# Second-layer attention with scores made twice in fp32r, keys on partitions, and sums from a [V, ones] product

## The diff under test

`attention` and the preparation block are replaced by one function, `turned_attention`, with one block for everything. Keys and queries are split in a high and a low fp32r part; the high operand stacks both on 128 partitions, and the rest operand holds the other part together with rows for slope or forget term and for the negated maxima. `queries_by_keys` makes the scores once with queries on partitions, only for the row maxima; these are turned by PE and copied by ACT into a row of the queries. `keys_by_queries` makes the scores again with keys on partitions, with maximum and mask in them, so that ACT's exponentials are at once the moving operand of the product with [V, ones], whose upper 64 rows hold the sums. The gates are spread over partitions by a product with a selection matrix. The two norms take their sums of squares over a product with ones, and the result stands already with channels on partitions. Compression weights load during the projection, and the compression has half as many products.

```diff
-        attention(nc, "nsa", sem, bank, ident, q_from(0, 1), [selected, compressed, window], 2, O, 0, slope)
-        attention(nc, "fox", sem, bank, ident, q_from(2, 2), [fox], 4, O, 4 * P, None,
-                  meanwhile=lambda sp: gemm.load_ahead(sp, block_pieces(ring, A["w_out_2"][0])))
...
+                   unrolled=True, width=width, meanwhile=load_small)
+        turned_attention(nc, A, bank, ident, vecT, T4, R2, slab, w1, w2, pe_rows, wf, bf, w_loaded, pe_loaded, f_loaded,
+                         hT, ring, gemm, tb)
         gemm.ahead = True
-
-        for name, at in (("gn_nsa", 0), ("gn_fox", 4)):
-            norm_to_cols(nc, name, sem, sb, bank, ident, O, VAT[name + "_2"], vecT, hT, at=at, width=4 * P, width_at=at * P)
...
+    NSA, ALL = HEADS, 2 * HEADS
+    SEL, WIN, CMP, FOX = range(4)
+    units_of = lambda H: (SEL, WIN, CMP) if H < NSA else (FOX,)
+    unit = lambda H, pos: 3 * H + pos if H < NSA else 3 * NSA + H - NSA
+    a_before = lambda H: 9 * H if H < NSA else 9 * NSA + 4 * (H - NSA)
+    s_before = lambda H, pos: 7 * H + 3 * pos if H < NSA else 7 * NSA + 3 * (H - NSA)
...
+    KSn, K2n = tb("nsa_keys_high", [P, 4, SEQ], F32R), tb("nsa_keys_rest", [P, 4, SEQ], F32R)
+    KSc, K2c = tb("cmp_keys_high", [P, 2, 32], F32R), tb("cmp_keys_rest", [P, 2, 32], F32R)
+    Vn, vC = tb("nsa_values", [P, TT, 4, P]), tb("cmp_values", [NCMP, 2, P])
+    QS, Q2 = tb("queries", [P, 2, SEQ], F32R), tb("queries_high", [P, 2, SEQ], F32R)
...
+    AB = lambda H, k: bank[k % 2 if H < NSA else (k + H) % 2]
+    OB, MB = bank[5:7], bank[7]
+    SB = lambda n: bank[2 + n % 3] if n < 7 * NSA else bank[2 + (n - 7 * NSA) % 2]
...
+            for i in range(2):
+                for l in range(CMP_STRIDE):
+                    mm = pe.matmul(bank[2 + i][:, 0:2 * NCMP], w1[:, i, l, :],
...
+            def queries_by_keys(H, pos):
...
+                for q in range(TT):
+                    n = at + q if pos != CMP or H >= NSA else at
+                    k = n - a_before(H)
+                    if k == 1 and H:
+                        pe.wait_ge(s["m_moved"], H)
+                    if k >= 2:
+                        pe.wait_ge(s["maxed"], n - 1)
+                    rows = slice(q * P, (q + 1) * P)
+                    if pos == CMP and H < NSA:
+                        out, keys = AB(H, k)[:, 32 * q:32 * q + 32], slice(0, 32)
+                    else:
+                        out, keys = AB(H, k)[:, 0:nk[q]], slice(0, nk[q])
+                    pe.matmul(out, QS[:, b, rows], high[:, keys], start=True, stop=False)
+                    mm = pe.matmul(out, Q2[0:96, b, rows], rest[0:96, keys], start=False, stop=True)
...
+            def turn_max(H):
+                n = len(units_of(H))
+                pe.wait_ge(s["maxed"], a_before(H + 1) if H + 1 < ALL else a_before(H) + 4)
+                for q in range(TT):
+                    mm = pe.transpose(AB(H, last_of(H))[0:n, q * P:(q + 1) * P], nm[:, H % 2, q, 0:n], ident[:, :])
+                mm.then_inc(s["m_turned"], 1)
...
+            def keys_by_queries(H, pos):
...
+                def tile(kt, out, last):
+                    keys, queries = slice(kt * P, (kt + 1) * P), slice(kt * P, SEQ)
+                    pe.matmul(out, high[:, keys], QS[:, b, queries], start=True, stop=False)
+                    pe.matmul(out, rest[0:rows, keys], Q2[0:rows, b, queries], start=False, stop=False)
+                    mm = pe.matmul(out[:, 0:P], identR[:, :], maskT[:, :], start=False, stop=True)
...
+                if pos == CMP and H < NSA:
+                    out = SB(n)[0:NCMP, :]
+                    pe.matmul(out, high[:, 0:NCMP], QS[:, b, :], start=True, stop=False)
+                    pe.matmul(out, rest[0:rows, 0:NCMP], Q2[0:rows, b, :], start=False, stop=False)
+                    pe.matmul(out, identR[0:NCMP, 0:NCMP], cmaskT, start=False, stop=True).then_inc(s["s_done"], 1)
+                    return
+                tile(0, SB(n)[:, :], True)
+                free(n + 1)
+                tile(1, SB(n + 1)[:, 0:384], False)
+                tile(3, SB(n + 1)[:, 384:512], True)
+                free(n + 2)
+                tile(2, SB(n + 2)[:, 0:256], True)
...
+            def values(H, pos, part=None):
...
+                if H < NSA:
+                    if U >= 1:
+                        pe.wait_ge(s["stored"], U)
+                    else:
+                        pe.wait_ge(s["gates_split"], 2)
+                    u = 3 * H + (1, 2, 0)[pos]
+                    pe.matmul(MB[0:HD, :], pick[:, u, :], GS[:, :], start=True, stop=True).then_inc(s["gate_wide"], 1)
+                if pos == CMP and H < NSA:
+                    pe.matmul(out[:, :], vC[:, H // 4, :], probs[0:NCMP, 0:SEQ], start=True, stop=True).then_inc(s["pv_done"], 1)
+                    return
+                v = (lambda kt: Vn[:, kt, 2 * pos + H // 4, :]) if H < NSA else (lambda kt: Vf[:, kt, H - NSA, :])
+                if part != 1:
+                    pe.matmul(out[:, :], v(0), probs[:, 0:512], start=True, stop=False)
+                    pe.matmul(out[:, P:], v(1), probs[:, 512:896], start=False, stop=False)
+                if part != 0:
+                    pe.matmul(out[:, 2 * P:], v(2), probs[:, 1024:1280], start=False, stop=False)
+                    pe.matmul(out[:, 3 * P:], v(3), probs[:, 896:1024], start=False, stop=True).then_inc(s["pv_done"], 1)
+            def sum_squares(n):
...
+                pe.matmul(SUM[:, :], ones[:, :], sqb[:, n % 2, :], start=n % 4 == 0, stop=n % 4 == 3).then_inc(s["summed"], 1)
...
+            for H in range(NSA):
+                keys_by_queries(H, SEL)
+                if H + 1 < NSA:
+                    queries_by_keys(H + 1, SEL)
...
+                keys_by_queries(H, WIN)
+                values(H, SEL)
+                if H + 1 < NSA:
+                    queries_by_keys(H + 1, WIN)
+                    queries_by_keys(H + 1, CMP)
+                keys_by_queries(H, CMP)
+                values(H, WIN)
+                turn_max(H + 1)
+                values(H, CMP)
+            for H in range(NSA, ALL):
+                keys_by_queries(H, 0)
+                if H + 1 < ALL:
+                    queries_by_keys(H + 1, 0)
+                if H > NSA:
+                    values(H - 1, 0, 0)
+                if H + 1 < ALL:
+                    turn_max(H + 1)
+                if H > NSA:
+                    values(H - 1, 0, 1)
+                    sum_squares(H - NSA - 1)
...
+                act.activation(probs[:, 0:512], SB(n)[:, :], ACT.Exp).then_inc(s["exp_done"], 1)
+                act.wait_ge(s["s_done"], n + 2)
+                act.activation(probs[:, 512:1024], SB(n + 1)[:, :], ACT.Exp).then_inc(s["exp_done"], 1)
+                act.wait_ge(s["s_done"], n + 3)
+                act.activation(probs[:, 1024:1280], SB(n + 2)[:, 0:256], ACT.Exp).then_inc(s["exp_done"], 1)
...
+                for q in range(TT):
+                    if at + q:
+                        dve.wait_ge(s["maxed"], at + q)
+                    dve.wait_ge(s["a_done"], at + q + 1)
+                    dve.tensor_tensor_reduce(junk[:, 0:nk[q]], AB(H, at + q - a_before(H))[:, 0:nk[q]], wide[:, SEQ - nk[q]:], 1.0, -3e38,
+                                             ALU.add, ALU.max, nm[:, H % 2, q, pos:pos + 1]).then_inc(s["maxed"], 1)
+            def store(H, pos):
+                U = unit(H, pos)
+                out, at = OB[U % 2], slice(H % 2 * HD, (H % 2 + 1) * HD)
+                dve.wait_ge(s["pv_done"], U + 1)
+                link(dve.reciprocal(w[:, :], out[HD:P, :]))
+                if H < NSA:
+                    dve.wait_ge(s["gate_wide"], U + 1)
+                    link(dve.tensor_tensor(w[:, :], w[:, :], MB[0:HD, :], ALU.mult))
+                if H < NSA and pos:
+                    dve.tensor_tensor(tmp[at, :], out[0:HD, :], w[:, :], ALU.mult).then_inc(s["stored"], 1)
+                    dve.wait_ge(s["stored"], U + 1)
+                    add = dve.tensor_tensor(acc(H), acc(H), tmp[at, :], ALU.add)
+                    if pos == CMP:
+                        add.then_inc(s["rows_done"], 1)
+                    else:
+                        link(add)
+                else:
+                    dve.tensor_tensor(acc(H), out[0:HD, :], w[:, :], ALU.mult).then_inc(s["stored"], 1)
+                    dve.wait_ge(s["stored"], U + 1)
...
+            for H in range(NSA):
+                maxima(H + 1, SEL if H + 1 < NSA else 0)
+                store(H, SEL)
+                if H + 1 < NSA:
+                    maxima(H + 1, WIN)
+                    maxima(H + 1, CMP)
+                fox_keys(H)
+                store(H, WIN)
+                store(H, CMP)
+                low_queries(H + 2)
...
+            for H in range(NSA, ALL):
+                if H + 1 < ALL:
+                    maxima(H + 1, 0)
+                if H > NSA:
+                    store(H - 1, 0)
```

(210 more changed lines are left out.)

451 lines of the change are left out of this document (441 added, 10 removed).

## The program it belongs to

```python
def masked_softmax(logits, mask):
    logits = jnp.where(mask, logits.astype(jnp.float32), NEG)
    m = jnp.max(logits, axis=-1, keepdims=True)
    e = jnp.exp(logits - m) * mask
    return e / jnp.maximum(jnp.sum(e, axis=-1, keepdims=True), 1e-30)

def nsa_attention(q, k_c, v_c, k_s, v_s, k_w, v_w, gate_logits, slopes):
    ...
    gates = jax.nn.sigmoid(gate_logits.reshape(B, T, G, R, 3))
        ...
        lc = jnp.einsum('bqgrd,bcgd->bqgrc', qb, k_c).astype(jnp.float32) * scale
        lc = lc - sl[None, None, :, :, None] * dist_c[None, :, None, None, :]
        p_c = masked_softmax(lc, mask_c)
        o_c = jnp.einsum('bqgrc,bcgd->bqgrd', p_c.astype(v_c.dtype), v_c)
        ...
        o = gb[..., 0:1] * o_c + gb[..., 1:2] * o_s + gb[..., 2:3] * o_w

def fox_attention(q, k, v, f_logit):
    ...
    c = jnp.cumsum(jax.nn.log_sigmoid(f_logit.astype(jnp.float32)), axis=1).transpose(0, 2, 1)
        ...
        l = jnp.einsum('bqhd,bshd->bhqs', qb, k).astype(jnp.float32) * scale
        l = l + (cb[..., None] - c[:, :, None, :])
        mask = (kpos[None, :] <= t[:, None])[None, None]
        pr = masked_softmax(l, mask)
        o = jnp.einsum('bhqs,bshd->bqhd', pr.astype(v.dtype), v)

def second_block(x, ...):
        ...
        kc = compress(k_c.reshape(B, T, G, Dh), w_cmp1_k[i], w_cmp2_k[i], pe_cmp_k[i])
        vc = compress(v_c.reshape(B, T, G, Dh), w_cmp1_v[i], w_cmp2_v[i], pe_cmp_v[i])
        o_nsa = nsa_attention(...)
        o_fox = fox_attention(...)
        mix = jnp.concatenate([rmsnorm_2(o_nsa, gn_nsa[i]), rmsnorm_2(o_fox, gn_fox[i])], axis=-1)
        h = h + mix @ w_out[i]
        h = h + moe(rmsnorm_2(h, ln2[i]), w_router[i], b_router[i], w_up[i], b_up[i], w_down[i], b_down[i])
```

## Baseline

| what | value |
|---|---|
| time, median of 3 runs | 3431.13 us (3424.13 to 3432.4) |
| profiled execution, its own time | 3426.37 us |
| its span | 3424.8 us |
| PE busy | 2992.6 us (87%) |
| PE weight loads busy | 2386.0 us (70%) |
| DVE busy | 1963.9 us (57%) |
| ACT busy | 1619.9 us (47%) |
| POOL busy | 303.7 us (9%) |
| last matmul of the second layer's input projection starts | 1407.94 us |

### One profiled run, no edit

One profiled execution on the slowest core, in us unless ns is written; L12 is line 12 of the kernel. 1 busy time (PEld: TensorE's weight loads), 2 busy tenths in 40 slices (PEclk: granted clock), 3 DMA queues, 4 the chain that ended last, 5 costly groups with the idle time before them and its releaser, 6 DMA issues. The chain is left out here.

```text
span 3424.8 us, 39141 instructions
## 1 busy us (share of the span) xinstructions
PE 2992.6 (87%) x12711; PEld 2386.0 (70%) x12711; DVE 1963.9 (57%) x2092; ACT 1619.9 (47%) x1820; POOL 303.7 (9%) x276
## 2 busy tenths in 40 slices
PE   6849688797799989699997559999999999999947
PEld 5538455585688868577876538888888888888825
DVE  2442333324342432233333449999999999999953
ACT  3332322322231321223343148888888888888722
POOL 0020000000000000000000121211212112112120
PEclk9979655798999999755568569999999999999968
DMA  4153000122122222300010159999999999999950
GB/s 156 62 194 143 0 0 0 49 99 74 49 99 99 99 74 88 51 1 0 0 50 1 42 226 384 388 372 389 377 382 388 375 384 377 382 387 378 370 207 25
DMA packets 172352, 618.20 MB, mean 181 GB/s; under 512 B 16950, under 2 KB 42184, under 8 KB 136304
## 3 DMA queue, kind: packets, MB, share of 16 engines
q1 hardware_dynamic: 152328, 554.20, 42.9%
q0 software_dynamic: 14768, 44.15, 3.4%
q10 hardware_dynamic: 5184, 18.88, 1.3%
HBM read 575.70 MB, written 41.45 MB: 180 GB/s over the span
## 5 line engine op out<-in xcount | busy, mean ns | idle before, releaser
L1530 DVE TENSOR_TENSOR unit_low<-weight_ring,unit_high 128x2048 fp32r<-128x2048 f32 x280 | 670.8, 2415 | 42.5 <-ACT unit_high L1603 42.5
L1446 PE MATMUL bank<-unit_high,hT_high 128*128 128x512 f32 x1680 | 666.8, 397 | 6.5 <-DVE hT_low L1542 4.5
L1448 PE MATMUL bank<-unit_high,hT_low 128*128 128x512 f32 x1680 | 657.1, 391 | 0.0
L1447 PE MATMUL bank<-unit_low,hT_high 128*128 128x512 f32 x1680 | 656.9, 391 | 0.0
L1603 ACT ACTIVATE unit_high<-weight_ring 128x2048 fp32r<-128x2048 f32 x280 | 536.8, 1918 | 190.3 <-PE bank L1448 169.1
L178 DVE TENSOR_TENSOR split_low<-weight_ring,split_high 128x2048 fp32r<-128x2048 f32 (+1 forms) x92 | 208.1, 2270 | 650.4 <-ACT split_high L175 650.4
L175 ACT ACTIVATE split_high<-weight_ring 128x2048 fp32r<-128x2048 f32 (+1 forms) x92 | 173.6, 1896 | 685.8 <-PE bank L158 654.5
L1446 PEld LDWEIGHTS bank<-unit_high,hT_high 128*128 128x128 f32 x1680 | 317.3, 189 | 83.3 <-issue 17.1
L1448 PEld LDWEIGHTS bank<-unit_high,hT_low 128*128 128x128 f32 x1680 | 316.9, 189 | 66.9
L1447 PEld LDWEIGHTS bank<-unit_low,hT_high 128*128 128x128 f32 x1680 | 317.4, 189 | 62.9
L1530 DVE TENSOR_TENSOR unit_low<-raw_units,unit_high 128x2048 fp32r<-128x2048 f32 x140 | 352.1, 2553 | 1.4 <-ACT unit_high L1603 1.4
(11 more groups left out here) (400 smaller groups left out, 4229.8 us busy)
## 6 DMA issues: line engine op xcount, KB each, us to landing
weight_ring<-in_w_up SPq DMA_DIRECT2D x226, 1024.0 KB, 7.0
weight_ring<-in_w_down SPq DMA_DIRECT2D x86, 1024.0 KB, 8.6
raw_units<-in_w_up SPq DMA_DIRECT2D x70, 1024.0 KB, 8.7
raw_units<-in_w_down SPq DMA_DIRECT2D x70, 1024.0 KB, 5.2
weight_ring<-in_w_in SPq DMA_DIRECT2D x36, 1024.0 KB, 7.4
expert_out<-expert_rows ACTq DMA_DIRECT2D x36, 512.0 KB, 7.7
expert_out<-blank_rows POOLq DMA_DIRECT2D x31, 512.0 KB, 21.3
weight_ring<-in_w_out SPq DMA_DIRECT2D x8, 1024.0 KB, 7.2
```

Source lines behind the costliest of these rows:

```text
L1446: pe.matmul(bk, h[:, k, :], wh, start=first, stop=False)
L1447: pe.matmul(bk, h[:, k, :], wl, start=False, stop=False)
L1448: return pe.matmul(bk, l[:, k, :], wh, start=False, stop=last)
L1530: dve.tensor_tensor(ul[:, u % SPLIT, :], raw[raw_at(i, u)], uh[:, u % SPLIT, :].bitcast(F32), ALU.subtract)\
```

## Timing with the edit

Slower: a run takes 1.3% more time than it did.

The changed kernel is slower: 3460.55 us (median of 4, 3456.95 to 3476.05) against 3427.63 us for the kernel before. The ratio is 1.0133, with a 95% interval of 1.0099 to 1.0168, which is 34 to 58 us: clear of the noise, and under 2%. The profiled execution took 3458.4 us.

A forecast was written before the change was run, and what follows sets the result against it. The prediction took PE as the stage's bound, with DVE as second limit. Preparation 52, first-kind heads 190, second-kind heads 75 and norms 15 make 332 us against 434, 102 us less: 3329 us, range 3270 to 3390.

The forecast's parts named there:

- The price of a store: DVE in first-kind heads: three stores of three or four 512-element operations at 0.69 us each, within about 16 us a head.
- PE and DVE waiting for each other: First-kind heads: engines wait where stores stand between two sets of maxima, so 24 us a head, 190 us against 284.
- PE's work: PE in a first-kind head: 28,000 cycles, 23 us at 1.2 GHz and 12 us at 2.4 GHz.
- A forecast met by luck: First-kind heads: 24 us a head taken between the clocks, 190 us in all against 284.
- The preparation: Ahead of the heads: loses late weight loads and half the compression products, gains key copies and masks, 52 us for 70.
- The second-kind heads with the norms: After the first-kind heads: 75 us for eight heads, up from roughly 50, and norms down from about 30 to 15.
- The other side: Changed stage: clock stays at 1.2 GHz, PE and DVE blocks run serially, 523 us and 3520 us total; slower had chance 0.03.

## Looking back

### Why the prediction was wrong

The forecast was 3329 us, with a stage (preparation, heads of both kinds and norms, up to the output projection) of 332 us where the kernel before takes 430.9; the kernel takes 3460.55 us and the stage 486.0 us, 154 us more than forecast. The main cause is DVE's reciprocal of the softmax sums, 64x512, which takes 3.36 us and stands 32 times in the chain between PE and DVE. With a copy of 0.69 us in its place (the division by the sums left out) the stage took 377.3 us, and with each reciprocal made twice 592.8 us. The second cause is that PE and DVE wait for each other more than was allowed for: with only the order of their instructions changed the stage took 420.2 us, and with both edits 325.9 us.

- **The price of a store, the step that failed.** A store is DVE's work on one finished output: the reciprocal of the sums, the product with the gate, the product with the values' result, and a sum. The prediction took its three or four operations of 512 elements at about 0.69 us each, from the rows of the maxima. That holds for the products (0.68 us) and not for the reciprocal. DVE was put at 16 us a head of the first kind; it was busy for 22.7 us (181.4 over 8), and 15.0 us with the copy. So the error in DVE's work is this one operation, 2.67 us three times a head. Taking it away shortened the stage by 108.7 us, 78.4 of it in the first kind and 30.2 in the second, where the operations by themselves make 85 us.
- **The profile of before held a hint.** The reciprocals there are 128x1 at 154 ns and 128x4 at 178 ns: 8 ns for each further element, which for 512 is an estimate of over 4 us. I took the price of another operation of the same width instead.

```profile
L801 DVE RECIPROCAL fox_rinv<-fox_rsum 128x1 f32<-128x1 f32 x26 | 4.0, 154 | 0.7 <-ACT fox_prob L882 0.7
...
L310 DVE RECIPROCAL gn_nsa_stat<-gn_nsa_stat 128x4 f32<-128x4 f32 x1 | 0.2, 178 | 1.7 <-ACT gn_nsa_stat L298 1.7
```

- **PE and DVE waiting for each other, seen but too small: the second step that failed.** The prediction had 24 us a head, between the clocks, with most of DVE's work hidden behind PE's. The measured head took 39.9 us. With only the order changed (the next head's maxima ahead of the stores on DVE, its scores ahead of the products with values on PE, the gate product behind them) it took 31.8 us, the stage 420.2 us and the kernel 3411.41 us, level with the kernel before (0.9987, 0.9952 to 1.0021). Of these 64.9 us in the first-kind heads 32.6 are idle time of PE that went, and 32.3 are products that ran at a higher clock. How they divide among the three moves of that order was not tried; PE's wait for the bank of the gate product, at least, did not shrink (37.7 us before, 40.3 us after).
- **PE's work was sized too small.** The forecast was 28,000 cycles a head, 23 us at the low and 12 us at the high clock. PE was busy for 26.7 us a head, which is 32,000 cycles even if all of it had been at 1.2 GHz; with both edits it was 19.9 us at a mean granted clock of 0.78, an estimate of 37,000. The sum counted columns, and a short product takes longer than its columns. Here, at a granted clock of 0.50, products of 128 columns start 0.22 and 0.21 us after one another, where 128 columns are 0.11 us:

```profile
1602.19 0.41 PE L1036 MATMUL bank<-queries,nsa_keys_high 128*128 128x128 f32 x1
...
1602.41 0.41 PE L1037 MATMUL bank<-queries_high,nsa_keys_rest 99*128 99x128 f32 x1
...
1602.62 0.41 PE L1038 MATMUL bank<-causal_maskT,ident_r 128*128 128x128 f32 x1
```

- **The clock moved with the waits.** With the same 593 products the granted clock of the first-kind heads was 0.60 where PE idled for a third of the stretch and 0.78 where it idled for a sixth, so both edits brought more than the idle time that they took away. The copy alone, which leaves PE's instructions and their order as they are, took it to 0.69, so what DVE does moved PE's clock in this kernel. Waits are not all that matters for it, as the kernel before ran these heads at 0.50 with PE busy for 97% of the time, on small fp32 products.
- **A forecast met by luck.** The copy and the new order together gave 23.8 us a head, 190.4 us for the eight, and the forecast was 190. That kernel leaves the division out, and its PE has, by the estimate above, about a third more cycles than forecast, at a mean granted clock of 0.78: these differences cancel, and the agreement does not bear out the forecast's picture.
- **The preparation** was forecast at 52 us. It took 43.5 us where the kernel before took 66.8, and no experiment changed it.
- **The second-kind heads with the norms** were forecast at 90 us and took 123.5. With the copy in the stores they took 93.3 us, so this is again the reciprocal.
- **The other side.** The prediction's strongest way to a slower kernel was the low clock with everything one after the other, 39 us a head of the first kind (23 on PE and 16 on DVE) and 18 us a head of the second kind, a time of 3520 us. The first-kind head came out at 39.9 us, which is luck in part: both terms were higher (26.7 and 22.7 us) and they overlapped for 9.4 us. The picture of the two engines taking turns was nearer to the truth than the forecast's. A slower kernel was given 0.03, and one within 2% of the kernel before, as it came out, 0.02.

The Trainium skill, page "VectorE: DVE Perf Modes", section "First, the fixed hardware budget", says that the reciprocal is an iterative divide with a repeat count of 8. The traces agree that it is dear for each element: between one and 512 elements it costs (3359 - 154) / 511 = 6.3 ns an element, while the masked maximum goes from 291 ns at 128 to 691 ns at 512, 1.04 ns an element. That is a factor of 6.0; that the repeat count is the reason is not shown by any run here.

### What to carry to other kernels

A softmax that puts its sums on the free dimension, and replicates them over partitions so that they line up with the output, turns reciprocals of one element in each partition (154 ns) into one of 512 (3359 ns), and the price follows the elements of a row and not the number of partitions. A layout that takes the reciprocal before the sums are spread was not run. Price every operation by a row of the same operation at two widths, never by its neighbour's. When two engines hand work back and forth through single banks, add up their busy times first and take overlap off only where the order of both queues and the spare banks allow it: here a head took 39.9 us, where the larger busy time was 26.7 us and the sum of both 49.3 us, and moving instructions alone was worth 65 us of 319, half of it idle time and half a higher clock.

### What the runs showed of the hardware

The reciprocal takes 3359 ns for 64x512 read from a PSUM bank, 3354 ns for 128x512 in the norms and 3340 ns for 8x512 in the forget term, where it reads no PSUM bank: neither the number of partitions nor the other memory changes it by 1%.

```profile
L1380 DVE RECIPROCAL mean_squares<-mean_squares 128x512 f32<-128x512 f32 x2 | 6.7, 3354 | 0.7 <-ACT mean_squares L1216 0.7
...
L1355 DVE RECIPROCAL weight_ring<-squares 8x512 f32<-8x512 f32 x1 | 3.3, 3340 | 0.0
```

The custom operation that adds a mask and takes the maximum in one pass costs what the plain maximum cost in the kernel before (691 ns against 692 for 512, 557 against 558 for 384, 424 against 425 for 256, 291 against 292 for 128) and 83 ns more to read the accumulator. The granted clock of PE in the first-kind heads moved with the waits on DVE: 0.59 with the reciprocals doubled, 0.60 as changed, 0.66 with the order changed, 0.69 with the copy, 0.78 with both, all with the same products. It is no rule of the busy share: the kernel before was granted 0.50 there with PE busy for 97% of the time.
